# Last layer norm of a two-block transformer: the mean in two parts, the squares taken from the uncentred sum

### What is the reference?

```python
def layer_norm(x, g, b):
    mu = jnp.mean(xf, -1, keepdims=True)
    var = jnp.mean(jnp.square(xf - mu), -1, keepdims=True)
    y = (xf - mu) * lax.rsqrt(var + LN_EPS) * g + b
...
    for e in range(N_EXPERTS):
        out = out + combine[:, e:e + 1] * swiglu(t, wg[e], wu[e], wd[e])
...
        h = layer_norm(ALPHA * h + f, ln2_g[i], ln2_b[i])
    return h[:, N_META:]
```

### What does the change do?

The mean of the sum is split. When the seventh expert's part has been added, GpSimd adds the eight feature tiles of `RES` into `RSUM` (seven dependent additions of 128 x 256, in its program ahead of the last expert's down product); within that product TensorE multiplies `RSUM` by ones, and VectorE takes the mean off `RES` (four operations). The last expert's own mean comes from its row sums: ScalarE's evacuation gives them with `accum_out`, VectorE spreads them over 128 columns, and two float32 matmuls with the scatter matrix, between the halves of the last scatter, bring them to the tokens. ScalarE squares `RES` behind each addition of the last part; the square of that part's mean is subtracted from the mean of the squares. VectorE centres `RES` by four subtractions ahead of the variance's step. The arm for many tokens stays as it was.

```diff
--- before.py
+++ after.py
@@ -276,6 +276,7 @@
                 SHH = [sb(f"SHH{i}", [P, 11, P], F32R, sp) for i in range(2)]
                 SHL = [sb(f"SHL{i}", [P, 11, P], F32R, sp) for i in range(2)]
                 CO = sb("CO", [P, 2], F32, sp)
+                YS = sb("YS", [P, 2], F32, sp)
             with ExitStack() as sp:
                 EHH = [sb(f"EHH{i}", [P, 11, S], F32R, sp) for i in range(2)]
                 EHL = [sb(f"EHL{i}", [P, 11, S], F32R, sp) for i in range(2)]
@@ -283,6 +284,8 @@
         OF, OH, OL = flat(SQ), flat(XH), flat(XL)
         mtmp = [flat(XC)[:, i * 512:(i + 1) * 512] for i in range(2)]
         mtm2 = [flat(XC)[:, 1024 + i * 512:1024 + (i + 1) * 512] for i in range(2)]
+        YB = OFF7 = DG[:, 0:2, :].rearrange("p a b -> p (a b)")
+        RSUM = OFF7SQ = BC[:, M:T]
         lg, e1, e2, q1, q2, cm, s1, s2, msk, rk = (C8[:, i, :, :] for i in range(10))
 
         xh_f = lambda kt: XH[:, kt, M:T]
@@ -970,6 +973,13 @@
                                                 start=tt == 0, stop=tt == 1)
                         ins.then_inc(*m.inc("group_sp", ("gather", j, q, hl)))
 
+                def first_mean():
+
+                    b, old = bank("first_mean", ("off_mean", 3))
+                    vacant(old)
+                    w.wait_ge(*m.of("sum_first", KD - 1))
+                    pe.matmul(PS[b][:, 0:S], ones, RSUM, start=True, stop=True).then_inc(*m.inc("group_sp", "first_mean"))
+
                 def scatter(x, js):
                     k = x % 2
                     for j in js:
@@ -1005,8 +1015,22 @@
                     turn = gate_up("sp", x, 1, lambda kt, i: GH[j % 2][:, kt, mine], lambda kt, i: GL[j % 2][:, kt, mine], operand, None,
                                    between)
                     down("sp", x, 1, lambda kt, i: SHH[k][:, kt, :], lambda kt, i: SHL[k][:, kt, :],
-                         lambda g, kt: turn() if (g, kt) == (1, 0) else None, lambda g, i: [("expert_out", (x, g))])
-                scatter(7, range(4))
+                         lambda g, kt: turn() if (g, kt) == (1, 0) else first_mean() if x == 7 and (g, kt) == (0, 9) else None,
+                         lambda g, i: [("expert_out", (x, g))])
+                scatter(7, (0, 1))
+                b, old = bank("last_part")
+                vacant(old)
+                for g in range(2):
+                    w.wait_ge(*m.of("spread_sum", g))
+                    ins = pe.matmul(PS[b][:, 0:S], YB[:, g * P:(g + 1) * P], SX[1][:, :].bitcast(F32), start=g == 0, stop=g == 1)
+                ins.then_inc(*m.inc("group_sp", "last_part"))
+                scatter(7, (2, 3))
+                b, old = bank("sp_var")
+                vacant(old)
+                for kt in range(KD):
+                    w.wait_ge(*m.of("last_sq", kt // 2))
+                    ins = pe.matmul(PS[b][:, 0:S], ones, SQ[:, kt, M:T], start=kt == 0, stop=kt == KD - 1)
+                ins.then_inc(*m.inc("group_sp", "sp_var"))
 
             def every_token():
                 def operand(kt):
@@ -1057,11 +1081,9 @@
             state = (list(line), list(frees), at[0], dict(w.seen))
             with w.eng.If(few <= P):
                 sparse()
-                last_norm("sp", "added", [(7, j) for j in range(4)])
             line[:], frees[:], at[0], w.seen = state[0], state[1], state[2], dict(state[3])
             with w.eng.Else():
                 every_token()
-                m.other_arm("last_sum")
                 last_norm("et", "back_added", [(1, 1)] * 4)
 
         class Splits:
@@ -1294,11 +1316,11 @@
                 for kt in range(KD):
                     act.activation(RES[:, kt, :], SQ[:, kt, :], ACT.Identity, bias=small(bname, l * KD + kt)).then_inc(*m.inc("y_out", (name, kt)))
 
-            def last_norm():
+            def last_norm(sem, keys, X):
                 act.preload_act_table_set(LOG_EXP)
                 for j in range(4):
-                    w.wait_ge(*m.of("last_centred", j))
-                    act.activation(SQ[:, 2 * j:2 * j + 2, M:T], XC[:, 2 * j:2 * j + 2, M:T], ACT.Square,
+                    w.wait_ge(*m.of(sem, keys[j]))
+                    act.activation(SQ[:, 2 * j:2 * j + 2, M:T], X[:, 2 * j:2 * j + 2, M:T], ACT.Square,
                                    scale=D ** -0.5).then_inc(*m.inc("last_sq", j))
                 w.wait_ge(*m.of("last_v"))
                 act.activation(SQ[:, 6, M:T], SQ[:, 5, M:T], ACT.Ln).then_inc(*m.inc("last_guess", "log"))
@@ -1499,8 +1521,12 @@
                         w.wait_ge(*m.of("slots_out", x))
                         if x >= 1:
                             w.wait_ge(*m.of("expert_low", (x - 1, g)))
-                        act.activation(OF[:, g * 512:(g + 1) * 512], bank(("sp", "down", x, g, 0))[:, :], ACT.Copy,
-                                       scale=CO[:, k:k + 1]).then_inc(*m.inc("expert_out", (x, g)))
+                        if x < 7:
+                            act.activation(OF[:, g * 512:(g + 1) * 512], bank(("sp", "down", x, g, 0))[:, :], ACT.Copy,
+                                           scale=CO[:, k:k + 1]).then_inc(*m.inc("expert_out", (x, g)))
+                        else:
+                            act.activation(OF[:, g * 512:(g + 1) * 512], bank(("sp", "down", x, g, 0))[:, :], ACT.Copy,
+                                           scale=CO[:, k:k + 1], accum_out=YS[:, g:g + 1]).then_inc(*m.inc("expert_out", (x, g)))
                         w.wait_ge(*m.last("expert_out"))
                         if x >= 2:
                             w.wait_ge(*m.of("group_sp", ("scatter", x - 2, 3)))
@@ -1539,14 +1565,14 @@
             with w.eng.If(few <= P):
                 arm[0] = "group_sp"
                 sparse()
-                last_norm()
+                last_norm("added", [(7, j) for j in range(4)], RES)
             sp.at, sp.made, w.seen = state[0], state[1], dict(state[2])
             m.count["w_high"] = sp.made
             with w.eng.Else():
                 arm[0] = "group_et"
                 every_token()
                 m.other_arm("last_sq", "last_guess", "last_out")
-                last_norm()
+                last_norm("last_centred", range(4), XC)
 
 
 
@@ -1824,12 +1850,24 @@
             def last_norm(tag):
                 mean, var = bank((tag, "last_mean"))[:, 0:S], bank((tag, "last_var"))[:, 0:S]
                 v, t, r = SQ[:, 5, M:T], SQ[:, 7, M:T], BC[:, M:T]
-                w.wait_ge(*m.of("last_sum", "mean"))
-                for j in range(4):
-                    vec.scalar_tensor_tensor(XC[:, 2 * j:2 * j + 2, M:T], mean.unsqueeze(1).to_broadcast([P, 2, S]), -1.0 / D,
-                                             RES[:, 2 * j:2 * j + 2, M:T], ALU.mult, ALU.add).then_inc(*m.inc("last_centred", j))
-                w.wait_ge(*m.of("last_sum", "var"))
-                vec.tensor_scalar(v, var, LN_EPS, None, ALU.add).then_inc(*m.inc("last_v", 0))
+                if tag == "sp":
+                    w.wait_ge(*m.of("group_sp", "last_part"))
+                    vec.tensor_scalar(OFF7, bank("last_part")[:, 0:S], 1.0 / D, None, ALU.mult).then_inc(*m.step("off_step"))
+                    w.wait_ge(*m.last("off_step"))
+                    vec.tensor_tensor(OFF7SQ, OFF7, OFF7, ALU.mult).then_inc(*m.step("off_step"))
+                    for j in range(4):
+                        vec.tensor_tensor(XC[:, 2 * j:2 * j + 2, M:T], RES[:, 2 * j:2 * j + 2, M:T], OFF7.unsqueeze(1).to_broadcast([P, 2, S]),
+                                          ALU.subtract).then_inc(*m.step("off_step"))
+                    w.wait_ge(*m.last("off_step"))
+                    w.wait_ge(*m.of("group_sp", "sp_var"))
+                    vec.scalar_tensor_tensor(v, bank("sp_var")[:, 0:S], LN_EPS, OFF7SQ, ALU.add, ALU.subtract).then_inc(*m.inc("last_v", 0))
+                else:
+                    w.wait_ge(*m.of("last_sum", "mean"))
+                    for j in range(4):
+                        vec.scalar_tensor_tensor(XC[:, 2 * j:2 * j + 2, M:T], mean.unsqueeze(1).to_broadcast([P, 2, S]), -1.0 / D,
+                                                 RES[:, 2 * j:2 * j + 2, M:T], ALU.mult, ALU.add).then_inc(*m.inc("last_centred", j))
+                    w.wait_ge(*m.of("last_sum", "var"))
+                    vec.tensor_scalar(v, var, LN_EPS, None, ALU.add).then_inc(*m.inc("last_v", 0))
                 w.wait_ge(*m.of("last_guess", "root"))
                 vec.tensor_tensor(t, r, r, ALU.mult).then_inc(*m.step("last_step"))
                 w.wait_ge(*m.last("last_step"))
@@ -2115,8 +2153,19 @@
                         r = RES[:, 2 * j:2 * j + 2, M:T]
                         w.wait_ge(*m.of("group_sp", ("scatter", x, j)))
                         w.wait_ge(*m.of("added", (x - 1, j) if x else (-1, j)))
+                        if x == 7:
+                            w.wait_ge(*m.of("off_mean", j))
```

(30 more changed lines are left out.)

### What did one profiled run look like?

The page is one execution under the profiler, slowest core; times in us unless marked ns, Lnnn a source line. Parts: engine busy times, 40 slices in busy tenths (PEclk is TensorE's granted clock), DMA queues, the critical chain, the costliest instruction groups (busy, mean ns, idle before and its releaser), DMA issues.

```text
span 1737.8 us, 29873 instructions
## 1 busy us (share of the span) xinstructions
PE 1678.0 (97%) x12150; PEld 1559.0 (90%) x12150; DVE 1192.6 (69%) x1766; ACT 950.0 (55%) x1298; POOL 621.3 (36%) x438
## 2 busy tenths in 40 slices
PE   8999999999989999999999999999999999999997
PEld 6988999998889999987999999988888888888885
DVE  4665655556565545987775545898777888788895
ACT  4556554336555533545454433544447777777774
POOL 4133442013334402032020002121047787886863
PEclk8999999999999999999999999999889999999999
DMA  8532445554244555432335444533327989888993
GB/s 286 198 122 98 154 173 187 191 183 176 103 146 170 178 187 200 155 122 100 144 114 203 170 173 176 176 133 111 119 101 277 339 332 338 325 333 329 348 343 109
DMA packets 50206, 339.90 MB, mean 196 GB/s; under 512 B 5575, under 2 KB 7839, under 8 KB 10351
## 3 DMA queue, kind: packets, MB, share of 16 engines
q1 hardware_dynamic: 47344, 328.79, 51.6%
q0 software_dynamic: 2720, 9.13, 1.7%
HBM read 336.76 MB, written 1.13 MB: 194 GB/s over the span
## 4 chain that ended last, share of the span: by engine, by line
PE 79%; DVE 10%; ACT 6%; issue 3%; POOL 2%; DMA 0%; DVEq 0%; SPq 0%; ACTq 0%; POOLq 0%
PE bank L481 14%; PE bank L483 13%; PE bank L482 13%; PE bank L904 4%; PE bank L905 4%; PE bank L906 4%; DVE CA L1892 3%; DVE wl L1568 3%; ACT wh L1123 3%; PE bank L617 2%; PE bank L618 2%; PE bank L619 2%; PE bank L935 2%; PE bank L937 2%; PE bank L936 2%
## 5 line engine op out<-in xcount | busy, mean ns | idle before, releaser
L1568 DVE TENSOR_TENSOR wl<-stg,wh 128x2048 fp32r<-128x2048 f32 (+1 forms) x310 | 680.1, 2199 | 260.2 <-ACT wh L1123 259.5
L1123 ACT ACTIVATE wh<-stg 128x2048 fp32r<-128x2048 f32 x310 | 592.2, 1911 | 206.9 <-PE bank L483 97.3
L481 PE MATMUL bank<-xh,wh 128*128 128x256 f32 (+1 forms) x1322 | 381.8, 289 | 3.2 <-DVE xl L1614 1.7
L483 PE MATMUL bank<-xh,wl 128*128 128x256 f32 (+1 forms) x1322 | 378.6, 286 | 0.0
L482 PE MATMUL bank<-xl,wh 128*128 128x256 f32 (+1 forms) x1322 | 377.8, 286 | 0.0
L2224 POOL TENSOR_TENSOR wl<-stg,wh 128x512 fp32r<-128x512 f32 x132 | 323.4, 2463 | 114.9 <-ACT wh L1123 95.9
L481 PEld LDWEIGHTS bank<-xh,wh 128*128 128x128 f32 x1322 | 251.1, 190 | 7.5 <-issue 6.7
L483 PEld LDWEIGHTS bank<-xh,wl 128*128 128x128 f32 x1322 | 251.2, 190 | 0.0
L482 PEld LDWEIGHTS bank<-xl,wh 128*128 128x128 f32 x1322 | 250.7, 190 | 0.1
L904 PE MATMUL bank<-wh,GH 128*128 128x512 f32 (+3 forms) x400 | 148.2, 370 | 1.8 <-ACT wh L1123 1.1
L905 PE MATMUL bank<-wh,GL 128*128 128x512 f32 (+3 forms) x400 | 146.5, 366 | 0.0
(11 more groups left out here) (319 smaller groups left out, 3440.1 us busy)
## 6 DMA issues: line engine op xcount, KB each, us to landing
stg<-in_w SPq DMA_DIRECT2D x310, 1024.0 KB, 4.8
BT<-bias_scratch POOLq DMA_DIRECT2D x3, 1024.0 KB, 11.9
BT<-bias_scratch POOLq DMA_DIRECT2D x1, 2048.0 KB, 12.0
BB<-bias_scratch POOLq DMA_DIRECT2D x2, 1024.0 KB, 7.4
res<-in_x SPq DMA_DIRECT2D x1, 1024.0 KB, 6.4
stg<-in_w SPq DMA_DIRECT2D x2, 512.0 KB, 7.8
BB<-bias_scratch POOLq DMA_DIRECT2D x2, 512.0 KB, 7.7
out<-res SPq DMA_DIRECT2D x4, 256.0 KB, 3.4
```

The costliest lines, as they stand in the source:

```text
L481: pe.matmul(out, wh, xh(kt), start=kt == 0, stop=False)
L483: ins = pe.matmul(out, wl, xh(kt), start=False, stop=kt == KT - 1)
L1123: act.activation(WH[u % NW][:, :], stg[u % NS][:, :], ACT.Copy).then_inc(*m.inc("w_high", u))
L1568: vec.tensor_tensor(WL[u % NW][:, 0:n], stg[u % NS][:, 0:n], WH[u % NW][:, 0:n].bitcast(F32), ALU.subtract).then_inc(*m.inc("w_low_v", u))
```

### How long did it take before?

| what | value |
|---|---|
| time, median of 3 | 1741.21 us (1739.91 to 1745.18) |
| profiled execution: time, span | 1739.6 us, 1737.8 us |
| TensorE busy, share of the span | 1678.0 us, 97% |
| VectorE, ScalarE, GpSimd busy | 1192.6, 950.0, 621.3 us |
| chain that ended last, by engine | PE 79%, DVE 10%, ACT 6%, issue 3%, POOL 2% |
| last expert's down product, 1700.0 to 1715.3 us: busy | PE 15.28, DVE 8.65, ACT 8.25, POOL 11.37 us |
| behind it, 1715.3 to 1738.0 us: busy | PE 9.58, DVE 10.57, ACT 9.15, POOL 0.00 us |

### What was expected?

TensorE was taken to set the end, through the last down product and then a chain of small steps to the output. 6.4 us of stall less 3.5 gained in the tail made 2.9 us more: 1744.0 us, range 1740.0 to 1747.0.

### What happened to the run time?

The kernel needs nearly the same time, 0.5% more.

The changed kernel takes 1751.07 us (median of 5, 1748.09 to 1752.56) against 1741.21 us before (5 runs, 1739.91 to 1745.18): ratio 1.005, 95% interval [1.0039, 1.0061], by that ratio slower by 8.7 us [6.8, 10.6] (the medians differ by 9.9). The prediction was 1744.0 us in a range of 1740.0 to 1747.0.

The account below looks back on a forecast made before the run.

Parts of the forecast that it names:

- the price of the additions: GpSimd, last down product: seven dependent additions take 5.3 to 9.7 us, say 8.
- the clock behind the stall: Last down product behind TensorE's stall: the prediction has no term for a slower clock.
- Tail, 3.5 us gained: Chain behind the last down product: squares follow the additions, so the tail gains about 3.5 us.
- VectorE and not TensorE sets the variance's time: Tail: variance's matmuls would end near 1722.7, but VectorE, in order, comes to the variance near 1723.5.
- the 0.5 assumed: Tail: two matmuls between the scatters and the late subtraction of the first mean cost some 0.5 us more.
- the prediction's own steps: Tail: the variance's evacuation moves from 1727.39 to near 1723.5, with some 0.5 us more for matmuls and late subtraction.
- Stall, 6.4 us: Last down product: third weight unit from the end ready near 1713.3, wanted near 1706.9; TensorE stands still about 6.4 us.
- the contended price: GpSimd beside VectorE's work: 1.39 us an addition, 9.7 for all seven; with splits at 2.8 the stall is 8.9.
- the split behind them, put at 2 us: GpSimd, split of the third weight unit from the end, behind the additions: 1.3 to 2.8 us, say 2.
- The 1.39: Price in us of one GpSimd addition beside VectorE's work, against about 0.75 alone.

Follow-up runs that it names:

- the additions spread: Changed kernel with the same seven additions put one by one between the splits of the last expert's second and third gate and up groups: 1742.96 us, ratio 1.0003.

### Why was the prediction wrong?

**The main cause.** The change loses time because GpSimd's seven dependent additions stand, 9.9 us on end, ahead of the split of the third weight unit from the end. In the kernel before, that split was over at 1706.22, and TensorE took the unit up at 1706.92, as the timelines of GpSimd and TensorE show (start us, us, what), so 0.7 us could be spared:

```profile
1703.36 2.86 POOL L2224 TENSOR_TENSOR wl<-stg,wh 128x512 fp32r<-128x512 f32 x1
1706.92 0.39 PE L935 MATMUL bank<-wh,SHH 128*128 128x512 f32 x1
```

Afterwards the split starts 9.9 us later and, with VectorE done, is 1.6 us shorter (1.26 instead of 2.86); 8.3 us of delay less the 0.7 are the 7.6 us of the stall. TensorE stops for 7.6 us in the last down product, and comes out of it at half clock (granted 0.50): eleven matmuls take 0.43 us each instead of 0.23, which costs another 2.2 us. With the additions alone put into the kernel before, the last down product took 26.04 us instead of 15.60; with only the additions left out of the changed kernel the time was 0.9975 of the kernel before [0.9965, 0.9985].

**The stall was forecast; its size and the clock behind it were not.** The prediction had the shorter tail on the one side and a stall of TensorE behind GpSimd's additions on the other, 6.4 us lost less 3.5 gained, 2.9 us slower. The parts that the change acts on came out 7.0 us slower, and the runs 8.7 [6.8, 10.6]. Two terms failed: the price of the additions, put at 8 us and measured at 9.9, and the clock behind the stall, put at nothing and measured at 2.2. With the stall as measured and the clock at full speed the sum would be 7.6 less 3.4, 4.2 us slower or 1745.4 us, still inside the range; the clock takes it out.

- *Tail, 3.5 us gained.* Close: 3.41 us (22.48 to 19.07), in part by errors that cancel. As forecast, VectorE and not TensorE sets the variance's time: TensorE's sums end at 1738.2, VectorE's four subtractions at 1738.7. The late start of the scatter's second half cost 1.1 us (it starts 3.35 us after the last evacuation's start instead of 2.22), not the 0.5 assumed: taking off the first mean stands in VectorE's queue behind the split of the first half's output, and the second half's split begins 2.6 us after the evacuation's start instead of 1.4. VectorE's steps behind it took 0.4 us less than summed, so of the 3.4 us that the prediction's own steps give (from 1727.39 to 1723.5, and 0.5) 3.1 are left up to the variance, and in the profiles compared the output after the last activation took 0.3 us less (3.58 instead of 3.86; 3.51 to 3.86 over the six kernels).
- *Stall, 6.4 us.* Undersized by 1.2: 7.6 us. The additions were put at 8 us, from 0.75 alone and 1.39 beside VectorE. They took 9.9, more than the 9.7 that the prediction had for all seven at the contended price; the split behind them, put at 2 us, took 1.26, which took back part of the error. The 1.39 was a mean of two sizes, and no instruction took it. Of the 64 GpSimd multiplications of 128 x 256 that it averages in the kernel before, 32 took 0.61 to 0.66 us and 32 took 2.14 to 2.46. Each of the long ones started beside a split of VectorE and ended 0.47 us after it; 30 of the short ones met no VectorE instruction. One of either kind, and the split that the first one met, in the timelines of GpSimd and VectorE of the kernel before:

```profile
196.03 2.14 POOL L2298 TENSOR_TENSOR fu<-ft 128x256 f32<-128x256 f32 x1 [2.22 <-ACT ft L1243]
198.87 0.61 POOL L2298 TENSOR_TENSOR fu<-ft 128x256 f32<-128x256 f32 x1 [0.70 <-ACT ft L1243]
```

```profile
195.41 2.29 DVE L1568 TENSOR_TENSOR wl<-stg,wh 128x2048 fp32r<-128x2048 f32 x1 [1.14 <-ACT wh L1123]
```

  In the changed kernel four of the seven took 0.71 to 0.76 us, and three, those that started beside a split of VectorE, 2.13 to 2.34. The first shows it, in the timelines of GpSimd and VectorE:

```profile
1707.36 2.34 POOL L2428 TENSOR_TENSOR bc<-res 128x256 f32<-128x256 f32 x1
```

```profile
1707.34 1.76 DVE L1594 TENSOR_TENSOR wl<-stg,wh 128x1536 fp32r<-128x1536 f32 x1 [0.64 <-ACT wh L1145]
1710.08 2.06 DVE L1594 TENSOR_TENSOR wl<-stg,wh 128x1536 fp32r<-128x1536 f32 x1 [0.97 <-ACT wh L1145]
```

  The addition is issued 0.02 us behind VectorE's split and ends 0.6 us after it (1709.70 against 1709.10), as if it had begun when the split ended; the other two long ones end 0.6 us after a split too. The split at 1710.08, which comes while an addition has 0.46 us to go (it runs from 1709.78 to 1710.54), takes 2.06 us instead of 1.76. The Trainium skill, page "SBUF — State Buffer", section "Who interferes with whom", has the rule: a VectorE instruction with two SBUF inputs contends with a GpSimd instruction that reads SBUF, the port pair that they share is "an exclusive lock", and the order of issue decides which of the two waits. By that rule the first wait comes out in full as the rows have it; in the second the split lost 0.30 of the 0.46 us that the rule would make it wait. No run takes VectorE's splits away, so this cause of the price rests on the rows.
- *The clock, not in the sum.* This step was missing. The prediction let the down product go on at full speed after the stall. The granted clock fell within the 7.5 us of idling and stood at 0.50 until 1723.3; the eleven matmuls there took 4.75 us instead of 2.5. With TensorE kept busy by matmuls that nothing reads in the same wait, the clock stayed at 1.00, the down product took 2.17 us less, and the ratio was 1.003 [1.0019, 1.004] instead of 1.005. The Trainium skill, page "TensorE: Matmul & The Clock Gate", section "Part 1: The HAM clock gate", says that half speed is the resting state and that activity releases it; the rows of this stretch agree, 1.2 GHz behind the idling and 2.4 GHz from 1723.3 on, after eleven matmuls.
- *The first mean's matmul, not in the sum:* 0.43 us on TensorE in the middle of the down product, 0.41 in the run without the additions.

7.6 and 2.2 and 0.4 less 3.4 are 6.8 us; the cut at the events gives 7.0.

**The 4 us ahead of the down product.** The changed kernel's profile was 4.07 us late at the seventh expert's second evacuation, behind code that the change does not touch. Of these, 3.9 came within 160 us: ScalarE begins the split of the same weight unit at 343.0 us in the kernel before and 342.9 in the changed one, and that of the unit twenty further on at 498.7 and 502.5. The granted clock shows why; by stretches (columns: start and end, us, then busy time and count of PE, PEld, DVE, ACT, POOL, then the clock, the DMA share and GB/s), first the kernel before, then the changed one:

```profile
378.50:385.00 6.50, 6.50 (x57) 6.50 (x58) 2.95 (x15) 2.50 (x3) 1.95 (x3) 1.00 0.34 141
491.00:494.60 3.60, 3.60 (x33) 3.60 (x33) 2.74 (x3) 2.34 (x2) 0.23 (x2) 1.00 0.32 134
```

```profile
378.50:385.00 6.50, 6.50 (x32) 6.50 (x32) 2.25 (x14) 1.34 (x3) 0.79 (x2) 0.50 0.32 136
491.00:494.60 3.60, 3.47 (x16) 3.50 (x17) 0.84 (x2) 1.75 (x1) 1.23 (x2) 0.53 0.89 291
```

TensorE is busy for 9.97 of these 10.1 us, but they hold 48 matmuls instead of 90. In the 18.5 us before the first of these drops, from 360.0 to 378.5, TensorE was busy for all 18.50 us at a granted clock of 1.00, in both kernels. So no idling in the profile explains this drop, which is not what the rule quoted above would give; what brought it stays open. The kernel without the additions has the whole rest of the change and shows 1.00 in both stretches; the kernel before with the additions alone shows 1.00 too, and the two other changed kernels show lower clocks there. Up to the same event these four profiles were 2.0, -0.2, 2.4 and 4.6 us late (without the additions, the additions alone, the stall filled, the additions spread); the first 2.0 had come within the first 70 us. So the parts of the program that the change acts on are compared with the measured ratios, without that head:

| kernel | from the seventh expert's second evacuation to the end, us against before | measured, us against before |
|---|---|---|
| the changed kernel | +7.0 | +8.7 [6.8, 10.6] |
| without the additions | -2.8 | -4.4 [-6.1, -2.6] |
| the additions alone | +10.1 | +11.8 [7.7, 16.0] |
| the stall filled with matmuls | +4.7 | +5.2 [3.3, 7.0] |
| the additions spread over gaps | +0.5 | +0.5 [-1.6, 2.4] |

All five agree within their intervals, so no lasting cost ahead of the last expert has to be assumed. Whether the changed program falls into those two stretches of lower clock more often than the old one is left open: one profile of each kernel cannot tell. For the changed kernel the remainder of 1.7 us is inside the interval.

### What carries over to other kernels?

Work that is moved "off the path" to an idle engine goes into that engine's queue in order: ask which instruction behind it the critical engine waits for, and how much time that one had to spare (here 0.7 us, against 9.9 us of additions). An engine that is busy 36% of the span can be the last to finish just where the work is put. Price a contended instruction from the longest rows of its kind (here 2.14 us), not from a mean that mixes both (1.39), count how many will meet the other engine (here three of seven), and add to a stall of TensorE of this length the slower clock behind it, here 2.2 us on top of 7.6.

### What was not expected of the hardware?

- In the changed kernel a 128 x 256 float32 addition on GpSimd took 0.71 to 0.76 us, and 2.13 to 2.34 when VectorE's 1.76 us split was in the way: three times as long, and no value between. In the kernel before, 64 multiplications of the same shape took 0.61 to 0.66 us or 2.14 to 2.46, with no value between either.
- A single wait of TensorE cost more than itself: after 7.5 us of idling the granted clock stood at 0.50 for 4.7 us of matmuls. With the additions alone in the kernel before, the matmuls behind the same wait took 0.43 us too.
- The same code, run in two kernels, differed by some 4 us because the granted clock fell to 0.50 in a stretch in which TensorE was busy throughout, and had been before it (32 matmuls instead of 57 in 6.5 us, and a second such stretch later), in one of the profiles and not in the other.
